# V's scratch by pair of heads, and another opening of the input projection

**Trace summary.** How to read it: one execution, slowest core, us unless ns; L and a number is a source line. 1 busy time by engine, 2 the same in 40 slices (tenths; PEclk the granted TensorE clock), 3 DMA queues, 4 the chain that set the end, 5 groups by cost and what they waited for, 6 DMA issues and landing times.

```text
span 1072.9 us, 18780 instructions; the slowest of 8 cores (1047.5 to 1072.9 us)
## 1 busy us (share of the span) xinstructions
PE 942.9 (88%) x6223; PEld 515.5 (48%) x6288; DVE 541.4 (50%) x861; ACT 422.8 (39%) x704; POOL 216.5 (20%) x208
## 2 busy tenths in 40 slices
PE   1579999899999988989699999886968888999997
PEld 1235444455544433334366445564645666644443
DVE  2557303456557453047831476773655757624334
ACT  2444223344545412344422222564555646722112
POOL 0123201122224454022300442111111111100000
PEclk9989999999999989999989999997898989999999
DMA  9998012234344219930098194397996998735332
GB/s 224 198 223 173 18 40 67 99 99 137 108 135 134 81 48 194 184 74 1 8 168 129 24 135 67 57 154 125 170 165 118 161 161 158 122 117 195 149 132 83
DMA packets 105787, 129.64 MB, mean 121 GB/s; under 512 B 42432, under 2 KB 88768, under 8 KB 100288
## 3 DMA queue, kind: packets, MB, share of 16 engines
q0 software_dynamic: 45136, 55.62, 35.3%
q1 hardware_dynamic: 51280, 62.27, 19.5%
q10 hardware_dynamic: 9280, 10.56, 3.0%
HBM read 160.59 MB, written 23.40 MB: 171 GB/s over the span
## 4 chain that ended last, share of the span: by engine, by line
PE 63%; DMA 16%; DVE 8%; issue 5%; ACT 5%; POOL 1%; SPq 1%; ACTq 1%; DVEq 0%; POOLq 0%
PE ps L689 31%; PE ps L828 12%; DMA arena<-vscr 7%; PE ps L768 5%; DMA arena<-w_in 5%; PE ps L687 5%; PE ps L755 2%; PE ps L735 2%; DMA vscr<-arena 2%; PE ps L673 2%; DVE arena L1068 1%; PE ps L699 1%; DVE arena L1084 1%; SPq L1354 1%; DMA arena<-b_s 1%
## 5 line engine op out<-in xcount | busy, mean ns | idle before, releaser
L689 PE MATMUL ps<-arena 128*128 128x512 bf16 (+1 forms) x2122 | 490.9, 386 | 34.2 <-DMA arena<-w_in 10.1
L689 PEld LDWEIGHTS ps<-arena 128*128 128x128 bf16 (+1 forms) x2176 | 210.3, 99 | 281.7 <-issue 52.2
L1265 POOL TENSOR_TENSOR arena<-arena 128x512 f32<-128x512 f32 (+1 forms) x68 | 101.1, 1488 | 309.7 <-ACT arena L873 309.6
L768 PE MATMUL ps<-arena 128*128 128x344 bf16 (+1 forms) x704 | 140.1, 327 | 11.6 <-DVE arena L996 11.2
L938 ACT ACTIVATE arena<-ps 128x512 bf16<-128x512 f32 x160 | 95.5, 597 | 108.3 <-PE ps L735 107.2
L1054 DVE TENSOR_TENSOR arena<-arena 128x256 f32<-128x256 f32 (+1 forms) x68 | 65.8, 967 | 120.8 <-ACT arena L873 119.6
L828 PE MATMUL ps<-arena 128*128 128x512 bf16 (+1 forms) x565 | 123.8, 379 | 2.3 <-DVE arena L1158 1.7
L1162 DVE TENSOR_TENSOR arena<-arena 128x512 bf16<-128x512 bf16 x160 | 67.0, 423 | 74.0 <-ACT arena L938 72.6
L860 ACT ACTIVATE arena<-ps 128x512 bf16<-128x512 bf16 (+1 forms) x68 | 39.0, 574 | 152.4 <-PE ps L699 152.4
L755 PE MATMUL ps<-arena 128*128 128x128 bf16 (+2 forms) x736 | 66.4, 222 | 30.6 <-DMA arena<-vscr 21.5
L768 PEld LDWEIGHTS ps<-arena 128*128 128x128 bf16 x704 | 69.0, 102 | 46.9 <-issue 16.7
(11 more groups left out here) (120 smaller groups left out, 827.7 us busy)
## 6 DMA issues: line engine op xcount, KB each, us to landing
arena<-w_in POOLq DMA_DIRECT2D x10, 2048.0 KB, 23.5
arena<-x_halo SPq DMA_DIRECT2D x16, 1024.0 KB, 8.4
arena<-x_own SPq DMA_DIRECT2D x16, 1024.0 KB, 5.0
arena<-w_in POOLq DMA_DIRECT2D x8, 1024.0 KB, 19.4
arena<-ckt POOLq DMA_DIRECT2D x16, 512.0 KB, 10.8
arena<-cvt POOLq DMA_DIRECT2D x16, 512.0 KB, 10.3
y_own<-arena SPq DMA_DIRECT2D x8, 1024.0 KB, 4.1
arena<-w_out POOLq DMA_DIRECT2D x13, 512.0 KB, 14.8
```

The costliest lines, as they stand in the source:

```text
L689: ins = E.matmul(out=nbank(k)[0:nt, :], lhsT=xnT[:, j, t0:t0 + nt], rhs=W[:, j, :], start=(j == 0), stop=(j == 15))
L768: ins = E.matmul(out=gbank(g), lhsT=WG[w % 3][:, j, cs:cs + 128], rhs=xnT[:, j, t0:t0 + nt], start=(j == 0), stop=(j == 15))
L1265: E.tensor_tensor(out=rt_.rearrange("p (h f) -> p h f", h=8)[0:nt], in0=raw_.rearrange("p (h f) -> p h f", h=8)[0:nt], in1=C, op=ALU.mult) ...
```

**Timings so far.**

| what | value |
|---|---|
| median of 3 runs | 1072.91 us (1072.24 to 1074.81) |
| the profiled execution's own time | 1074.49 us |
| its span on the slowest core (2) | 1072.9 us (cores 1047.5 to 1072.9) |
| TensorE (PE) busy | 942.9 us, 88% |
| VectorE / ScalarE / GpSimd busy | 541.4 / 422.8 / 216.5 us |
| DMA packets | 105787, of which 42432 are under 512 B |
| DMA busy share, 0 to 34.5 us / 34.5 to 60 / 60 to 100 / 650 to 800 | 0.99 / 1.00 / 0.92 / 0.76 |
| PE busy in the same stretches | 3.73 / 20.11 / 34.02 / 123.05 us |

**Task.**

```python
def _branch_inputs(x, pos, norm_g, w_in, ln_g, ln_b):
    z = _rms_norm(x, norm_g) @ w_in                # 2048 -> 7168 columns
    q, k, v, ga, u, vc, gb = jnp.split(z, SPLITS, axis=-1)
    q = _rope(q.reshape(hs), pos)                  # 16 heads x 64
    k = _rope(k.reshape(hs), pos)
    v = v.reshape(hs)
    u = jax.nn.gelu(u)
    vc = _layer_norm(jax.nn.gelu(vc), ln_g, ln_b)
    return q, k, v, ga, u, vc, gb
...
# attention: patterns (window, dilation) = (128,1), (512,4), (2048,16), merged by their softmax denominators
# _output: x + concat(o_attn * silu(ga), o_chunk * silu(gb)) @ w_out
```

**Patch.**

- V's scratch is laid out as [8 pairs, 3072 rows, 192]: 64 values of one head, 64 ones, 64 values of the other. The ones are set once in the two vbf buffers and written with every tile; Vt is read whole, and the writes to the scratch are issued by SyncE instead of ScalarE. The swap of the two heads of a pair in w_in's columns goes.
- norm's weights are loaded as one row and spread over the 128 partitions by four TensorE matmuls with a row of ones, and copied by VectorE.
- x blocks 0 to 3 have a buffer each and are requested at once. The first piece of w_in is loaded in four parts, and tiles 0 and 1 work through it part by part. The second piece is requested after x block 4 is normalised; pieces 2 and 3 later too.
- The first 32 tiles go piece by piece over the eight blocks.

The diff, cut to its core:

```diff
--- before.py
+++ after.py
@@ -60,10 +60,7 @@
 
     def nat(n, p):
         return (p, n, blk_rows(n)[1], blk_rows(n)[0])
-    out = [nat(n, 0) for n in range(4)]
-    out += [t for n in range(4) for t in (nat(n + 4, 0), nat(n, 1))]
-    out += [t for n in range(4) for t in (nat(n, 2), nat(n + 4, 1))]
-    out += [nat(n, 2) for n in range(4, 8)] + [nat(n, 3) for n in range(8)]
+    out = [nat(n, p) for p in range(4) for n in range(8)]
     out += [nat(n, p) for n in range(8, 20) for p in range(4)]
     out += [nat(n, p) for p in range(4) for n in range(20, 25)]
     out += [nat(n, p) for n in CBLK for p in (4, 5)]
@@ -105,16 +102,13 @@
 
 def order_p():
 
-    ev = [('W', 0), ('W', 1)]
-    st = dict(x=0, s=0, t=0, fr=0)
+    ev = [('W', 0), ('X', 0), ('X', 1), ('X', 2), ('X', 3), ('S', 0), ('S', 1)]
+    st = dict(x=4, s=2, t=0, fr=0)
 
     def build(n):
         while st['x'] <= min(n + 2, 24):
             ev.append(('X', st['x']))
             st['x'] += 1
-            if st['x'] <= 2:
-                ev.append(('S', st['s']))
-                st['s'] += 1
         while st['s'] <= min(n + 1, 24):
             ev.append(('S', st['s']))
             st['s'] += 1
@@ -129,12 +123,10 @@
                 build(st['t'])
             if k == FIRST_MID - 4:
                 build(8)
-            if k > FIRST_MID and (k - FIRST_MID) % 3 == 0 and st['t'] <= 24 and k < FIRST_MID + 48:
+            if k > FIRST_MID and (k - FIRST_MID) % 3 == 0 and st['t'] <= 24 and k <= FIRST_MID + 48:
                 build(st['t'])
-        if k == 2:
-            ev.append(('W', 2))
-        if k == 8:
-            ev.append(('W', 3))
+        if k in (3, 8, 14):
+            ev.append(('W', (3, 8, 14).index(k) + 1))
         ev.append(('N', k))
         if roped and k - roped[0] >= 2:
             ev.append(('F', ROPE_OF[roped.pop(0)]))
@@ -301,7 +293,7 @@
     v_samp = dout("v_samp", [16, 1024])
     vc_samp = dout("vc_samp", [16, 1024])
 
-    vscr = nc.dram_tensor("vscr", [3072, 8 * 128], BF16, kind="Internal").ap()
+    vscr = nc.dram_tensor("vscr", [8, 3072, 192], BF16, kind="Internal").ap()
 
     w_in_v = w_in.rearrange("(j p) c -> p j c", p=128)
     w_out_v = w_out.rearrange("(j p) c -> p j c", p=128)
@@ -338,7 +330,7 @@
         rtmp = [A.f32(512) for _ in range(2)]
         rob = [A.bf(512) for _ in range(2)]
         of = [A.f32(512) for _ in range(3)]
-        vbf = [A.bf(512) for _ in range(2)]
+        vbf = [A.bf(768).rearrange("p (h a c) -> p h a c", h=4, a=3) for _ in range(2)]
         tabs = [A.f32(128) for _ in range(7)]
         end_mark = A.p
 
@@ -383,8 +379,7 @@
         os_ = [A.f32(16) for _ in range(2)]
         assert A.p <= ln_mark
         A.p = ln_mark
-        Vo = A.bf(37 * 192 + 64)
-        Vt = Vo[:, 64:].rearrange("p (m c) -> p m c", m=37)
+        Vt = A.bf(37 * 192).rearrange("p (m c) -> p m c", m=37)
         KTsP = A.bf(8 * 128).rearrange("p (h t) -> p h t", h=8)
         A.p = s3_mark
         PTf = [A.bf(512) for _ in range(LAG + 1)]
@@ -651,6 +656,9 @@
 
         def tensor_program(E):
             E.wait_ge(s_const, 32)
+            E.wait_ge(s_gin, 16)
+            for q in range(4):
+                E.matmul(out=ps[:, 2048 + 512 * q:2560 + 512 * q], lhsT=onesf[0:1, :], rhs=grow[0:1, 512 * q:512 * q + 512], start=True, stop=True).then_inc(s_gps, 1)
             for ev in ORDERP:
                 if ev[0] == 'G':
                     g = ev[1]
@@ -675,6 +683,23 @@
                 elif ev[0] == 'N':
                     k = ev[1]
                     p, b, t0, nt = TILES[k]
+                    if k == 0:
+                        E.wait_ge(s_xa, 2)
+                        E.wait_ge(s_xb, 2)
+                        E.wait_ge(s_gbc, 4)
+                        for part in range(4):
+                            if part < 3:
+                                E.wait_ge(s_w0[part], 16)
+                            else:
+                                E.wait_ge(s_win[SLOT[0]], 16)
+                            for t in range(2):
+                                for j in range(4 * part, 4 * part + 4):
+                                    ins = E.matmul(out=nbank(t), lhsT=xnT[:, j, 128 * t:128 * t + 128], rhs=Wst[SLOT[0]][:, j, :], start=(j == 0), stop=(j == 15))
+                                if part == 3:
+                                    ins.then_inc(s_nat, 1)
+                        continue
+                    if k == 1:
+                        continue
                     if p < 4:
                         E.wait_ge(s_xa, b + 1)
                         E.wait_ge(s_xb, b + 1)
@@ -752,7 +776,7 @@
                     E.wait_ge(s_pt, u + 1)
                     for e in range(2):
                         for n, (vt, pc, to) in enumerate(unit_values(u, e)):
-                            ins = E.matmul(out=to, lhsT=Vo[:, 192 * vt + 128 * (1 - e):192 * vt + 128 * (1 - e) + 128], rhs=PTf[u % (LAG + 1)][:, pc].rearrange("p (r i) -> p r i", i=to.shape[2]), start=(u % 20 == 0 and n < 2), stop=False, skip_group_check=True)
+                            ins = E.matmul(out=to, lhsT=Vt[:, vt, 64 * e:64 * e + 128], rhs=PTf[u % (LAG + 1)][:, pc].rearrange("p (r i) -> p r i", i=to.shape[2]), start=(u % 20 == 0 and n < 2), stop=False, skip_group_check=True)
                     ins.then_inc(s_pv, 1)
                 elif ev[0] == 'G':
                     g, j0, j1 = ev[1], ev[2], ev[3]
@@ -874,23 +898,28 @@
                     elif p < 4:
                         if k in VSCR_OF:
                             v = VSCR_OF[k]
+                            if v == 0:
+                                E.wait_ge(s_v1, 2)
                             if v >= 2:
                                 E.wait_ge(s_vs[v % 2], 16 * (v // 2))
-                            E.activation(out=vbf[v % 2], in_=nbank(k), func=AF.Copy).then_inc(s_vbf, 1)
-                            E.wait_ge(s_vbf, v + 1)
-                            E.dma_start(out=vscr[n * 128:n * 128 + 128, cc:cc + 512], in_=vbf[v % 2]).then_inc(s_vs[v % 2], 16)
+                            E.activation(out=vbf[v % 2][:, :, 0:3:2, :], in_=nbank(k).rearrange("p (h e c) -> p h e c", h=4, e=2), func=AF.Copy).then_inc(s_vbf, 1)
+                            if k not in OWN_OF:
+                                E.wait_ge(s_vbf, v + 1)
+                                E.sem_inc(s_natf, 1)
                         else:
-                            for e in range(2):
-                                E.activation(out=Vs[0:16, cc:cc + 512].rearrange("p (h e c) -> p h e c", h=4, e=2)[:, :, e], in_=nbank(k)[0:16, :].rearrange("p (h e c) -> p h e c", h=4, e=2)[:, :, 1 - e], func=AF.Copy).then_inc(s_vsd2, 1)
+                            E.activation(out=Vs[0:16, cc:cc + 512], in_=nbank(k)[0:16, :], func=AF.Copy).then_inc(s_vsd2, 1)
+                            E.wait_ge(s_vsd2, 1 + p % 2)
                         if k in OWN_OF:
                             o = OWN_OF[k]
                             if o >= 3:
                                 E.wait_ge(s_of[o % 3], 16 * (o // 3))
                             E.activation(out=of[o % 3][0:nt, :], in_=nbank(k)[0:nt, :], func=AF.Copy).then_inc(s_vf, 1)
                             E.wait_ge(s_vf, OWNV.index(k) + 1)
+                            if k in VSCR_OF:
+                                E.wait_ge(s_vbf, v + 1)
+                            E.sem_inc(s_natf, 1)
                             dst = v_own[t0:t0 + 128, cc:cc + 512] if n < 24 else v_samp[:, cc:cc + 512]
                             E.dma_start(out=dst, in_=of[o % 3][0:nt, :]).then_inc(s_of[o % 3], 16)
-                        E.sem_inc(s_natf, 1)
                     elif p < 6:
                         pos, hh = CBLK.index(n), p - 4
                         c0 = 48 + 8 * (pos % 2)
@@ -1011,7 +1040,9 @@
                 E.scalar_tensor_tensor(out=a, in0=y[:, 0:nq], scalar=0.5, in1=a, op0=ALU.mult, op1=ALU.mult).then_inc(s_gm, 1)
 
         def vector_program(E):
-            E.wait_ge(s_gbc, 16)
+            for q in range(4):
+                E.wait_ge(s_gps, q + 1)
+                E.tensor_copy(out=gbc[:, 512 * q:512 * q + 512], in_=ps[:, 2048 + 512 * q:2560 + 512 * q]).then_inc(s_gbc, 1)
             for ev in ORDERP:
                 if ev[0] == 'S':
                     n = ev[1]
@@ -1241,10 +1274,21 @@
         def gpsimd_program(E):
             E.dma_start(out=ident, in_=ident_d).then_inc(s_const, 16)
             E.dma_start(out=onesf, in_=ones_d).then_inc(s_const, 16)
+            for q in range(2):
+                E.memset(vbf[q][:, :, 1, :], 1.0).then_inc(s_v1, 1)
             for ev in ORDERP:
                 if ev[0] == 'W':
                     p = ev[1]
-                    if 1 <= p < 4:
+                    if p == 0:
+                        for part in range(3):
+                            E.dma_start(out=Wst[SLOT[0]][:, 4 * part:4 * part + 4, :], in_=w_in_v[:, 4 * part:4 * part + 4, C_K:C_K + 512]).then_inc(s_w0[part], 16)
```

(64 more changed lines are left out.)

**Estimate beforehand.** TensorE was taken as the limit except where it starves, in the opening and on V's reads in attention. Opening, V reads and V writes summed to 1072.9 - 22 - 14 + 7 = 1044 us, range 1029 to 1060.

**Effect.** Change in run time: -1.1%.

The changed kernel takes 1060.51 us (1056.87 to 1065.12, 4 runs) against 1073.86 us (1072.24 to 1079.84, 4 runs) for the kernel before: a ratio of 0.9894, 95% interval 0.985 to 0.9938. It is about 1% faster, 13 us, where 29 us were forecast; 1060.51 lies just outside the range given. Any kernel here has some longer executions, with a lower granted clock on some cores: ratios and their intervals leave these out, while the medians of the experiments include them.

A forecast was written before the change was run, and what follows sets the result against it.

The forecast's parts named there:

- Opening: Start of the input projection: first piece near 30 us, second near 62, tile 8 near 63 instead of 85.69; 22 us won.
- V's reads: Attention: with a head pair lying together, 14 of the 21.5 us TensorE waits for V's scratch would go.
- the leftover: Attention: the rest of the 21.5 us of waits for V's reads returns as waits for the softmax chain.
- V's writes: Crowded last stage of K and V: 512 runs of 384 B per write, estimated 5 us more each; 7 us charged.
- The feared way to end slower: V tiles: writes outpace two buffers, 3 us at each of 48, second piece no sooner; about 1085 us; slower 0.06.

**Why the prediction was right about the direction, in part by luck, and wrong about the size.**

The kernel became 13 us faster (1073.86 to 1060.51, ratio 0.9894, interval 0.985 to 0.9938); 29 us were forecast, with a range of 1029 to 1060. The largest single cause shown is one x block (24) transposed ahead of its need by a one-character change of a comparison: alone in the kernel before it gave a ratio of 0.9927, some 8 of the 13 us, and the forecast didn't have it. The second, smaller one is V read from a scratch laid out by pair of heads: attention went from 266.2 to 255.5 us (medians over the cores), but the scratch's slower writes took part of it back, and alone it gave 0.996, with an interval (0.9916 to 1.0004) that includes no change. The opening of the kernel, the largest term of the forecast, gave nothing. The two parts that the forecast did count, scratch and opening, multiply to 0.998, so the right direction is largely owed to the part it overlooked: that is luck.

- **Opening, forecast 22 us: the step that failed.** The prediction had the ninth tile of the input projection (tile 8) start near 63 us instead of 85.69, the tiles before it following the loads without a break. It started at 85.34, and with the opening alone in the kernel before, the time was 1074.73 against 1072.43 us (ratio 1.0024, 0.9997 to 1.0052). What failed is its overlap: it took the loads to follow each other as their bytes allow, and had no term for requests that stand behind other work in engines that follow a fixed list. ScalarE had the square of x block 3 behind the copy of the first tile, and that tile waited for the first piece of w_in, which itself landed at 39.95 us and not near 30: six x blocks (6 MB) were requested before it had landed. Block 6 and the second piece are requested only when block 4 is normalised, and GpSimd had a multiplication ahead of the second piece, which was so requested at 57.69 us and not near 38; the DMA engines were busy 0.01 of the time between 40 and 53 us. With blocks 2 to 4 normalised ahead of the first tile and the second piece requested behind them, that share was 0.89 and the transposes of block 8 began 7.7 us earlier, 152.9 instead of 160.6 us. That is the part shown; it stands for a third of the 22 us, and no gain in the time was shown for it. In that kernel TensorE still waited 3.18 us for block 5 and 3.00 us for block 7, with ScalarE squaring them directly behind its copies and no load late; this was read from the trace and not tested. What more the 22 us would need stays open.
- **The new order of the first 32 tiles** was taken as neutral. It puts eight tiles of new x in a row, 3.62 us each, whereas before a tile of the second piece stood between those of the later blocks; in the changed kernel TensorE waited 5.18, 3.30 and 5.36 us for blocks 3, 5 and 7 and not for 4 and 6, but no run separated this from the rest of the opening.
- **Block 24, not in the sum at all.** The changed comparison (`<` to `<=`) stood in the diff and was overlooked. The trace of before showed the price: 4.19 us of waiting, and then a tile of 6.46 us instead of 3.62, mostly at 1.2 GHz. That one character in the kernel before gave 1063.85 us against 1072.43 (ratio 0.9927, 0.9894 to 0.996), and the last transposes of K came 7.2 us earlier. The Trainium skill ("TensorE: Matmul & The Clock Gate", Part 1: The HAM clock gate) describes an idle TensorE as put back to 1.2 GHz, and this trace agrees: the tile behind the wait took 6.46 us.
- **V's reads, forecast 14 us.** The mechanism held, the size was too large: 21.5 us of waiting was one core's, the slowest; the median core waited 16.9 us before and 9.0 after. The read of 2,048 runs, joined to 128 of 6 KB, landed in 11.2 us instead of 20.7 with half as many bytes again. Attention took 255.5, 252.4 and 255.9 us in three kernels with the new layout, 266.2, 258.8 and 265.9 in three with the old, on average 9.0 us less. The profiles of the old layout differ among themselves by 7 us, so the term is known to some us only. What remained is the read of 1,152 separate rows of 384 B, which the layout doesn't join: it lands in 21.7 us, against 12.0 before with 256 B rows. The prediction had the leftover as waits for the softmax chain; it is in part this read.
- **V's writes, forecast to cost 7 us.** Right in mechanism and near in size: the last V tiles took 9.4 us longer (44.8 against 35.4), and the stretch up to attention then took 5.9 us less; with the scratch alone changed it was 10.5 us longer and 3.7 less, 6.8 in all. With the same bytes from the same queue in 128 runs of 1,536 B in place of 512 of 384 B, the V tiles took 37.2 us, on a slower chip: the short runs cost it, the bytes hardly. The Trainium skill ("DMA: Bandwidth & Descriptors", Specifications) puts the smallest transfer for full rate at 512 B; the writes agree with it in direction, 384 B runs slow and 1,536 B runs fast, though no run here tried 512. The feared way to end slower, a cost at each of the 48 writes, didn't come: the slowest core's TensorE waited 13.1 us for emptied banks in the last V tiles, and 0.8 us before them. The 1085 us named for that way don't follow from its terms: 45 us on top of the V reads' gain and no gain in the opening make 1104.

The net of the scratch alone was a ratio of 0.996 (0.9916 to 1.0004): its reads gain, and its writes give much of it back. The whole change with the scratch laid out row by row, ones included, had a ratio of 0.9991 (0.9967 to 1.0014) on another chip, against 0.9894 by pair of heads: beside the same bytes by rows the layout is worth more than beside the smaller scratch of before, as far as two chips can be compared.

**What to carry to other kernels.**

Bytes over bandwidth is a bound, not a schedule: where engines follow one fixed list, walk the list from the slowest load on and ask for every request which instruction of which engine it stands behind. A layout moves its price between writer and reader, so count the runs on both sides and look at which transfer keeps short ones. Read every hunk of a diff against the waits in the trace, the one-character ones too: here a wait of 4.19 us at one tile cost another 2.84 us at the lower clock behind it.

**What the runs showed of the hardware.**

- Spreading 2,048 weights by four fp32 matmuls with one row took TensorE 7.16 us (10.85 to 18.0), about 1.7 us for each 128x512 result at a granted clock of 1.00, against 0.22 us for a bf16 matmul with 512 columns at full clock (3.45 us for 16). It also had to wait for the ones, requested at 2.23 us and landed at 10.85 us; so block 0 was normalised from 19.61 us on, against 15.32 before.
- With half as many bytes again in the same 4,736 runs per pair of heads, the median core waited 32.6 us for V in place of 16.9, though on a chip on which the kernel before was slower too (1085.2 against 1073.86 us), so the bytes' share of it isn't separated.
